# Feed-forward and output projections at 256 tokens: one 512-column and one 256-column matmul per weight tile, and rope tiles of 128 rows

## The edit

In the stages with 256 tokens whose weights are the stationary operand (output projection of RG-LRU, second feed-forward, output projections of the second block) the hi and the lo half of the input lie side by side in one tile. One matmul of 512 columns multiplies the rounded weight tile w_hi with both; it fills a whole bank, x_hi's part in columns 0 to 255 and x_lo's part in 256 to 511. The matmul with w_lo stays, at 256 columns, into 0 to 255. The two halves of a bank are added when it is read: for a residual by a second VectorE add, for gate and up by a ScalarE copy of the first half and a VectorE add of the second, ahead of the scaling with the norm. The stages hold (4 x 4 x 8 + 2 x 11 x 4 x 8 + 2 x 4 x 4 x 11 + 2 x 4 x 4 x 8) x 2 = 2880 weight tiles. The projections into the second block and all stages with 272 tokens keep their three matmuls. In the attention heads the rope tiles are cleared in partitions 0 to 63 once, and their matmuls take 128 rows.

```diff
@@ -139,8 +139,8 @@
         h = sb("h", [P, KD, T])
-        x_hi = sb("x_hi", [P, KD, T], F32R)
-        x_lo = sb("x_lo", [P, KD, T], F32R)
+        x_hl = sb("x_hl", [P, 2, KD, T], F32R)
+        x_hi, x_lo = x_hl[:, 0, :, :], x_hl[:, 1, :, :]
         raw = sb("raw", [P, RAW, SLOT])
@@ -171,8 +171,8 @@
         with ExitStack() as s:
-            hid_hi = sb("hid_hi", [P, KH, T], F32R, s)
-            hid_lo = sb("hid_lo", [P, KH, T], F32R, s)
+            hid_hl = sb("hid_hl", [P, 2, KH, T], F32R, s)
+            hid_hi, hid_lo = hid_hl[:, 0, :, :], hid_hl[:, 1, :, :]
             sil = sb("sil", [P, 2, T], F32, s)
@@ -380,6 +386,10 @@
+        def both_halves(b):
+            return ps[:, b, :].rearrange("p (h t) -> p h t", h=2)
         def chunk_at(t, c):
@@ -491,6 +501,20 @@
+            def use_slot_both(n, rn, kn, k0, a_hl, banks, first, last, at_chunk=None):
+                pe.wait_ge(lo_made, n + 1 + 4 * rn)
+                hi, lo = slot_view(w_hi, n % 2, kn, 256), slot_view(w_lo, n % 2, kn, 256)
+                for k in range(kn):
+                    if at_chunk is not None:
+                        at_chunk(k0 + k)
+                    for m, b in enumerate(banks):
+                        c = slice(P * m, P * m + P)
+                        pe.matmul(both_halves(b), hi[:, k, c], a_hl[:, :, k0 + k, :], start=first and k == 0, stop=False)
+                        mm = pe.matmul(ps[:, b, 0:SEQ], lo[:, k, c], a_hl[:, 0, k0 + k, :], start=False,
+                                       stop=last and k == kn - 1)
+                mm.then_inc(slot_done, 1)
             def bank(b, n=T, rows=slice(0, P)):
@@ -518,6 +542,23 @@
+            def turn_both(place, rn, kn, a_hl, at_chunk=None, behind=None):
+                for i in range(4):
+                    x, last = i % 2, i >= 2
+                    if not last:
+                        pair_wait(x, place.p[x] + rn)
+                    use_slot_both(place.n + i, rn, kn, kn * last, a_hl, (2 * x, 2 * x + 1), not last, last,
+                                  at_chunk if x == 0 else None)
+                    if behind and i in behind:
+                        behind[i]()
+            def turns_both(place, count, kn, a_hl, at_chunk=None, behind=None, add=0):
+                turn_both(place, add, kn, a_hl, at_chunk, behind)
+                with pe.Fori(1, count) as r:
+                    turn_both(place, r + add, kn, a_hl)
             def sum_squares(nm, blocks, tokens, b=4, sym=0):
@@ -530,7 +571,7 @@
             xh, xl = x_hi[:, :, :], x_lo[:, :, :]
-            swap_top = tab[64:P, TC["swap"][0]:TC["swap"][1]]
+            swap = tb("swap")
@@ -542,8 +583,9 @@
             pe.wait_ge(tables_in, 16)
+            pe.wait_ge(rope_padded, 4)
             pe.wait_ge(pair_free[0], 3)
-            pe.matmul(bank(6), swap_top, kr_raw[64:P, :], start=True, stop=True).then_inc(kr_rot, 1)
+            pe.matmul(bank(6), swap, kr_raw[:], start=True, stop=True).then_inc(kr_rot, 1)
@@ -566,7 +608,7 @@
                 pe.wait_ge(qr_out, hs + 1 + 2 * r)
-                pe.matmul(bank(1), swap_top, qr_raw[64:P, :], start=True, stop=True).then_inc(q_rot, 1)
+                pe.matmul(bank(1), swap, qr_raw[:], start=True, stop=True).then_inc(q_rot, 1)
                 for k in range(4):
@@ -589,7 +631,7 @@
                     pe.matmul(out, qn[:, u, q0:q0 + P], kn[:, u, 0:keys], start=True, stop=False)
-                    mm = pe.matmul(out, qr[64:P, q0:q0 + P], kr[64:P, 0:keys], start=False, stop=True)
+                    mm = pe.matmul(out, qr[:, q0:q0 + P], kr[:, 0:keys], start=False, stop=True)
                 mm.then_inc(ms_made, 1)
@@ -640,13 +682,17 @@
                 for half in range(2):
-                    turns(up_place(f, half), FT, 8, x_hi[:, :, 0:tokens], x_lo[:, :, 0:tokens], tokens,
-                          normed(nm) if half == 0 else None,
-                          {1: lambda: sum_squares(nm, 8, tokens)} if half == 0 else None)
+                    chunk_wait = normed(nm) if half == 0 else None
+                    behind = {1: lambda: sum_squares(nm, 8, tokens)} if half == 0 else None
...
                         pe.wait_ge(hid_ready, FT * (2 * f + half) + k // 2 + 1)
-                    turns(down_place(f, half), 4, 11, hid_hi[:, :, 0:tokens], hid_lo[:, :, 0:tokens], tokens, hidden)
+                    if tokens == SEQ:
+                        turns_both(up_place(f, half), FT, 8, x_hl[:, :, :, 0:SEQ], chunk_wait, behind)
+                        turns_both(down_place(f, half), 4, 11, hid_hl[:, :, :, 0:SEQ], hidden)
+                        continue
+                    turns(up_place(f, half), FT, 8, xh, xl, T, chunk_wait, behind)
+                    turns(down_place(f, half), 4, 11, hid_hi[:, :, :], hid_lo[:, :, :], T, hidden)
@@ -680,7 +726,7 @@
                 return at_chunk
-            turns(LWO, 4, 8, x_hi[:, :, 0:SEQ], x_lo[:, :, 0:SEQ], SEQ, split_pairs(0))
+            turns_both(LWO, 4, 8, x_hl[:, :, :, 0:SEQ], split_pairs(0))
             ffn(1, N_FFN1, SEQ)
@@ -813,7 +859,7 @@
                         pe.wait_ge(sp_ready, 8 + k // 2 + 1 + 8 * layer)
-                turns(after(B2, 2 * UNITS), 4, 8, xh2, xl2, SEQ, last_unit, add=rl)
+                turns_both(after(B2, 2 * UNITS), 4, 8, x_hl[:, :, :, 0:SEQ], last_unit, add=rl)
@@ -1006,6 +1052,23 @@
                         return one
+                    def read_both(r):
+                        def one(x):
+                            done = base - 2 * FT + r + 1
+                            act.wait_ge(slot_done, place.n + x + 3 + 4 * r)
+                            if x == 0:
+                                act.activation(sil[:, :, 0:SEQ], ps[:, 0:2, 0:SEQ], ACT.Copy).then_inc(gate_out, 1)
+                                return
+                            act.activation(gated[:, :, 0:SEQ], ps[:, 2:4, 0:SEQ], ACT.Copy).then_inc(up_out, 1)
+                            act.wait_ge(gate_scaled, done)
+                            act.activation(sil[:, :, 0:SEQ], sil[:, :, 0:SEQ], ACT.Silu).then_inc(sil_made, 1)
+                            act.wait_ge(gated_made, base + r + 1)
+                            act.activation(hid_hi[:, bass.ds(2 * r, 2), 0:SEQ], gated[:, :, 0:SEQ],
+                                           ACT.Copy).then_inc(hidhi_made, 1)
+                        return one
+                    if tokens == SEQ:
+                        read_out = read_both
                     if half == 0:
@@ -1282,12 +1345,15 @@
-            def add_residual(place, tokens, nm=None, add=0, sym=0):
+            def add_residual(place, tokens, nm=None, halves=0, add=0, sym=0):
...
                         hv = h[:, bass.ds(4 * r + 2 * x, 2), T - tokens:T]
+                        if tokens == SEQ:
+                            dve.tensor_tensor(hv, ps[:, 2 * x:2 * x + 2, SEQ:2 * SEQ], hv, ALU.add).then_inc(halves_added, 1)
+                            dve.wait_ge(halves_added, 8 * halves + 2 * r + x + 1 + 8 * sym)
                         dve.tensor_tensor(hv, ps[:, 2 * x:2 * x + 2, 0:tokens], hv, ALU.add).then_inc(pair_free[x], 1)
@@ -1298,9 +1364,9 @@
-            def rest_of_residual(place, width, tokens, nm, tail, begin=1, add=0, sym=0):
-                ro = add_residual(place, tokens, nm, add, sym)
+            def rest_of_residual(place, width, tokens, nm, tail, halves, begin=1, add=0, sym=0):
+                ro = add_residual(place, tokens, nm, halves, add, sym)
                 for r in range(begin, 1):
@@ -1308,9 +1374,9 @@
-            def into_norm(place, width, nm, gain, tokens, begin=0):
-                ro = add_residual(place, tokens, nm)
+            def into_norm(place, width, nm, gain, tokens, begin=0, halves=0):
+                ro = add_residual(place, tokens, nm, halves)
@@ -1337,6 +1403,8 @@
             dve.memset(ones[:], 1.0).then_inc(ones_made, 1)
+            for t in (kr_raw, kr, qr_raw, qr):
+                dve.memset(t[0:64, :], 0.0).then_inc(rope_padded, 1)
             clear(N_MIX0)
@@ -1436,14 +1504,32 @@
                                 dve.wait_ge(slot_done, place.n + 3 + 4 * r)
+                                if tokens == SEQ:
+                                    dve.wait_ge(gate_out, base - 2 * FT + 1 + r)
+                                    dve.tensor_tensor(sil[:, :, 0:SEQ], ps[:, 0:2, SEQ:2 * SEQ], sil[:, :, 0:SEQ],
+                                                      ALU.add).then_inc(pair_free[0], 1)
+                                    dve.wait_ge(rstd_made, nm.n0 + 1)
+                                    dve.wait_ge(pair_free[0], place.p[0] + 1 + r)
+                                    dve.tensor_tensor(sil[:, :, 0:SEQ], sil[:, :, 0:SEQ], rms(SEQ),
+                                                      ALU.mult).then_inc(gate_scaled, 1)
+                                    return
                                 dve.wait_ge(rstd_made, nm.n0 + 1)
...
                             dve.wait_ge(slot_done, place.n + 4 + 4 * r)
```

(29 more changed lines are left out.)

## The program it belongs to

```python
SEQ, N_META, D_MODEL, D_FF = 256, 16, 2048, 5632
def swiglu(h, w_gu, w_down):
    g, u = jnp.split(h @ w_gu, 2, axis=-1)
    return (jax.nn.silu(g) * u) @ w_down
def mla_mixer(h, w_in, q_norm, kv_norm, w_uq, w_ukv, w_o):
    ...
    q_rope = apply_rope(q_rope, cos[:, None, :], sin[:, None, :])
    k_rope = apply_rope(k_rope, cos, sin)
    ...
        scores = (jnp.einsum('bqhd,bkhd->bhqk', qn, k_nope)
                  + jnp.einsum('bqhd,bkd->bhqk', qr, k_rope)).astype(jnp.float32) * scale
    ...
    return out @ w_o
def rglru_mixer(h, w_in, ...):
    ...
    return (hs.astype(h.dtype) * yb) @ w_o
def first_block(...):
    ...
    for layer in range(DEPTH):           # layer 0: MLA, layer 1: RG-LRU
        ...
        h = h + mix
        h = h + swiglu(rms_norm(h, norm_ffn[layer]), ffn_w_gu[layer], ffn_w_down[layer])
    h = rms_norm(h, norm_final)
    return h[:, N_META:]
def second_block(...):
    for layer in range(DEPTH):
        h = rms_norm_2(x, norm_gain[layer])
        proj = jnp.einsum('bsd,dc->bsc', h, w_in[layer].astype(jnp.float32))
        ...
        x = x + jnp.einsum('bsc,cd->bsd', y, w_out[layer].astype(jnp.float32)).astype(x.dtype)
    return x
```

## Where the time went without the edit

| what | value |
|---|---|
| median of 3 runs | 3385.11 us (3383.5 to 3388.04) |
| the profiled execution's own time | 3381.43 us, span 3379.6 us |
| granted TensorE clock | 0.989 of full |
| TensorE busy | 3274.5 us, 97% of the span, 26274 matmuls |
| VectorE busy | 1806.5 us, 53% |
| ScalarE busy | 1519.2 us, 45% |
| DMA queues | 52% of 16 engines, 161 GB/s read |
| chain that ended last | PE 90%, DVE 4%, ACT 4%, issue 2% |
| line L488 (all the large products) in that chain | 80% |

### Its profile

How to read it: one execution, slowest core, us unless ns; L and a number is a source line. 1 busy time by engine, 2 the same in 40 slices (tenths; PEclk the granted TensorE clock), 3 DMA queues, 4 the chain that set the end, 5 groups by cost and what they waited for, 6 DMA issues and landing times.

```text
span 3379.6 us, 61516 instructions
## 1 busy us (share of the span) xinstructions
PE 3274.5 (97%) x26274; PEld 3172.2 (94%) x26274; DVE 1806.5 (53%) x1616; ACT 1519.2 (45%) x1577; POOL 0.2 (0%) x4
## 2 busy tenths in 40 slices
PE   7999999999999999899999999979999998999998
PEld 7778999999999999899999999979999998999998
DVE  5555554544544467655554455455565455556554
ACT  4444433333333366644333333345555544545553
POOL 0000000000000000000000000000000000000000
PEclk9999999999999999999999999989999999999999
DMA  5224555654556555455565555635555545555543
GB/s 182 71 71 138 174 174 178 196 171 159 174 176 192 158 174 168 148 189 181 191 201 177 175 187 195 202 114 149 155 159 152 148 151 147 152 162 159 155 136 125
DMA packets 532001, 546.33 MB, mean 162 GB/s; under 512 B 8208, under 2 KB 530704, under 8 KB 530704
## 3 DMA queue, kind: packets, MB, share of 16 engines
q1 hardware_dynamic: 531856, 544.21, 51.9%
HBM read 542.08 MB, written 2.10 MB: 161 GB/s over the span
## 4 chain that ended last, share of the span: by engine, by line
PE 90%; DVE 4%; ACT 4%; issue 2%; DMA 0%; DVEq 0%; ACTq 0%
PE ps L488 80%; ACT w_hi L825 2%; DVE w_lo L1226 1%; PE ps L591 1%; PE ps L592 1%; PE ps L572 1%; PE ps L750 1%; PE ps L565 1%; PE ps L742 1%; PE ps L712 1%; PE ps L733 0%; DVE xn L1251 0%; DVE x_lo L1247 0%; PE ps L758 0%; PE ps L706 0%
## 5 line engine op out<-in xcount | busy, mean ns | idle before, releaser
L1226 DVE TENSOR_TENSOR w_lo<-raw,w_hi 128x2048 fp32r<-128x2048 f32 (+3 forms) x505 | 1174.4, 2326 | 1343.7 <-ACT w_hi L825 1343.1
L488 PE MATMUL ps<-x_hi,w_hi 128*128 128x256 f32 (+1 forms) x6032 | 1720.3, 285 | 50.7 <-DVE x_lo L1247 25.6
L488 PE MATMUL ps<-x_lo,w_hi 128*128 128x256 f32 (+1 forms) x6032 | 1708.4, 283 | 0.0
L488 PE MATMUL ps<-x_hi,w_lo 128*128 128x256 f32 (+1 forms) x6032 | 1703.4, 282 | 0.0
L825 ACT ACTIVATE w_hi<-raw 128x2048 fp32r<-128x2048 f32 (+3 forms) x505 | 979.7, 1941 | 1232.3 <-PE ps L488 1174.5
L488 PEld LDWEIGHTS ps<-x_hi,w_hi 128*128 128x128 f32 x6032 | 1139.9, 189 | 66.1 <-DVE w_lo L1226 21.4
L488 PEld LDWEIGHTS ps<-x_lo,w_hi 128*128 128x128 f32 x6032 | 1137.8, 189 | 4.9 <-issue 4.8
L488 PEld LDWEIGHTS ps<-x_hi,w_lo 128*128 128x128 f32 x6032 | 1137.9, 189 | 0.0
L488 PE MATMUL ps<-hid_hi,w_hi 128*128 128x272 f32 (+1 forms) x1408 | 400.9, 285 | 2.6 <-DVE sil L1440 2.6
L488 PE MATMUL ps<-hid_hi,w_lo 128*128 128x272 f32 (+1 forms) x1408 | 401.0, 285 | 0.0
L488 PE MATMUL ps<-hid_lo,w_hi 128*128 128x272 f32 (+1 forms) x1408 | 399.4, 284 | 0.0
(11 more groups left out here) (240 smaller groups left out, 2166.8 us busy)
## 6 DMA issues: line engine op xcount, KB each, us to landing
raw<-ffn_w_gu_dram SPq DMA_DIRECT2D x176, 1024.0 KB, 5.0
raw<-w_in_dram SPq DMA_DIRECT2D x128, 1024.0 KB, 5.5
raw<-ffn_w_down_dram SPq DMA_DIRECT2D x64, 1408.0 KB, 6.6
raw<-w_out_dram SPq DMA_DIRECT2D x32, 1024.0 KB, 5.4
raw<-lru_w_in_dram SPq DMA_DIRECT2D x24, 1024.0 KB, 5.5
raw<-mla_w_o_dram SPq DMA_DIRECT2D x16, 1024.0 KB, 5.7
raw<-lru_w_o_dram SPq DMA_DIRECT2D x16, 1024.0 KB, 5.7
raw<-lru_y_gates_dram SPq DMA_DIRECT2D x8, 1280.0 KB, 5.6
```

The costliest lines, as they stand in the source:

```text
L488: mm = pe.matmul(out, l, r, start=first and k == 0 and i == 0, stop=last and k == kn - 1 and i == 2)
L1226: dve.tensor_tensor(w_lo[:, n % 2, 0:width], raw[:, n % RAW, 0:width], w_hi[:, n % 2, 0:width].bitcast(F32), ALU.subtract).then_inc(lo_mad ...
```

## Measured

The edit hardly moved the run time (-0.3%).

The change takes 3373.97 us (median of 9 runs, 3372.13 to 3376.71) against 3383.86 us before (median of 9 runs, the three of the table above and six more): a ratio of 0.997, 95% interval 0.996 to 0.998, so about 10 us faster. 3350 us was forecast: the direction is right, the size is less than a third. The profiled execution's span is 3374.9 us at a granted clock of 0.989, the same clock as before.

What follows compares the result with a forecast made beforehand. The prediction took TensorE to set the end, with 90% of the chain that ended last. From 3385 us it took 20 for wide matmuls, added 10 for read-out and took 25 for rope: 3350 us, range 3316 to 3374.

Steps and rivals of the forecast that it cites:

- The rope term: Attention heads: 128-row rope matmuls remove eight height changes of 0.2 us in each of 16 heads, saving 25 us.
- The wide matmul term: 256-token stages: one 512-column matmul replaces two of 256 in each of 2,880 weight tiles, saving 7 ns a tile, 20 us.
- The read-out term: Extra VectorE pass per bank pair: perhaps 0.2 us in each of 22 gate/up turns; with residual adds and stage ends, 10 us lost.
- The rival for a slower kernel: Columns cost the same, 64/128-row cost stays, longer VectorE and ScalarE chain stalls turns by 0.8 us: about 3405 us; slower 0.05.
- the height gap: Attention heads: fp32 pairs take 0.42 us where 64 and 128 rows alternate, 0.22 otherwise; the slower case has this stay.

## Looking back

### Why the prediction was right in its direction and wrong in its size

The forecast was 3350 us, 35 us less than before, from three terms: 20 us saved by wide matmuls, 10 us lost by the longer read-out, 25 us saved by the rope tiles. The measured gain is 10 us. The direction was right only because of the rope tiles: the forecast had the wide matmuls and their read-out together 10 us faster, and by themselves they made the kernel 18 us slower (3405.2 us against 3386.7 us).

**The main cause.** Reading a bank in two halves costs most of what the rope tiles give, and the wide matmul saves almost nothing. With the longer read-out and the old matmuls the kernel took 3380.2 us, and without that read-out 3358.5 us: 21.7 us. Two places pay it. With the next slot's rounding put ahead of the copies of hid_hi and hid_lo in the gate/up turns, and nothing else changed, the kernel took 3364.9 us, 9 us less than the change's 3374.0. With the second add into the residual left out it took 3361.2 us, 13 us less. The two together are 22 us; they were not tried in one kernel, but with the whole longer read-out left out the change took 3353.8 us, 20 us less (23 when each is taken from the kernel before of its own session).

**The rope term (25 us) was right.** The forecast read from the profile before that a pair of fp32 records of 128 columns takes 0.22 us between others of its height and 0.42 where 64 and 128 rows alternate, and counted eight such gaps in each of 16 heads. After, a head takes 11.17 us for 12.69, 1.52 us less where 1.6 were counted, and the stage behind the heads starts 23.8 us earlier. The rope part alone took 3358.5 us against 3386.7 us. (The gaps between the 64-row transposes and the first score stayed, and they had not been counted.)

**The wide matmul term (20 us) failed.** 256 columns took 117 ns, 106.7 of them for columns at 2.4 GHz, and 272 columns took 125.2 ns. The forecast named two explanations: a fixed cost of 10.8 ns a matmul (31 us) or a cost per column (nothing), and said that the profile spoke for the second, 0.46 ns a column in both cases. It then took a value between them, 7 ns a tile, for which no row stood. In the change 512 columns take 230 ns, 0.45 ns a column. In gate/up turns without the longer read-out 64 tiles took 22.40 us instead of 22.45, 0.8 ns a tile; in the down projections 352 tiles took 123.23 us instead of 124.74, 4.3 ns a tile. With 0.8 ns for the 2176 tiles outside the down projections and 4.3 ns for the 704 in them that makes an estimate of 4.8 us. The whole kernel with wide matmuls and no longer read-out took 3353.8 us against 3358.5 us with narrow ones, 4.7 us, though the intervals of these two overlap. The term is thus about 5 us instead of 20. Why the down projections gain more a tile stays open. The matmuls of the forget gate, whose stationary tiles are 8 or 16 columns wide, came every 0.116 us with 256 columns in the kernel before, so the time above 106.7 ns did not hang on the width of the stationary tile.

In the Trainium skill, "TensorE: Matmul & The Clock Gate", section "Back-to-back issue gap", the isolated gap of a single matmul is N/2.4 + 2.5 ns. By that rule one matmul less a tile saves its fixed part of 2.5 ns, an estimate of 7 us for 2880 tiles. This case's trace agrees in that the fixed part is small (0.8 to 4.3 ns a tile), but not in the gap itself: 117 ns at 256 columns and 230 at 512, where the rule gives 109 and 216. The measurement decides.

**The read-out term (10 us) was half of the truth.** For the gate/up turns the forecast saw the right chain, with 0.68 us of slack for one more pass of 0.7 us, and guessed 0.2 us a turn as what was left over. The turns grew from 22.45 to 22.88 us, 0.4 us in each of 22, or 9 us. The pass was sized right: it adds 0.71 us (the two VectorE passes on gated start at 1624.62 and 1625.33). The slack was not. The forecast took the slot as due at 1716.05, when ScalarE started the next w_hi, but TensorE had started it at 1715.85, in its timeline before:

```profile
1715.85 0.28 PE L488 MATMUL ps<-x_hi,w_hi 128*128 128x256 f32 x1
```

w_lo ended at 1715.37, so the slack was 0.48 us, and the slot now starts 0.33 us late. TensorE, once it has stood still, then starts with a matmul that takes 0.50 us instead of 0.39 and delays the next by 0.1 us, which the forecast did not have. That is the 0.4 us.

The other stages were charged with what was left of the 10 us, 5 to 6, with no wait followed, and they cost 13. In the two traces with and without the second add, the difference is 3 us in the output projection of RG-LRU, 1 in the down projections, and 4 and 5 in the two layers of the second block. In an output projection the added pass makes TensorE's next slot late at both pairs of a turn. At the first pair w_hi, w_lo and two adds follow the end of a slot. At the second, ScalarE's square stands ahead of the next w_hi and waits for the second add, so square, w_hi, w_lo, add and add form a loop of 6.23 us against a slot of 5.6 us. A turn takes 23.4 us instead of 22.4.

**The rival for a slower kernel** was half right: columns cost the same in a wide matmul, and the longer chain stalls turns, by 0.4 and not by 0.8 us. It failed in the height gap, which did go away.

### What to carry to other kernels

Where TensorE already takes its columns back to back, merging two matmuls into one of twice the columns gives only the fixed part of the pitch; get that part from two column counts in the trace (117 ns at 256 and 125 at 272 are one cost per column), and take the result even when a hope stands against it. Before work is added to an engine that is half idle, follow each loop of waits that passes through it, with what stands in the order of the other engines, and compare the loop with the slot that it must fit in: one more pass of 0.7 us per pair of banks on VectorE, which was 53% busy, cost 22 us. Read slack against the start of the work that waits, here TensorE's first matmul of the slot, and not against the start of something that follows the end of the slot before. If such a pass can't be left out, put the rounding that TensorE waits for ahead of the copies that nobody needs yet, which gave back 9 us here. fp32 matmuls of 64 and 128 rows that alternate cost 0.2 us at each change, and padding them to one height with zeros cost no time that shows here.

### What the runs showed of the hardware

- An fp32 matmul of 64 rows among ones of 128 rows cost 0.2 us at each change of height: 0.63 us for the 256-column pair of records before, 0.43 us with both at 128 rows; 24 us in 16 heads. The 64 rows lay in partitions 64 to 127, and height and place were not tried apart.
- fp32r matmuls cost 0.45 to 0.46 ns a column at 256, 272 and 512 columns at the full granted clock, above the 0.417 ns of 2.4 GHz; whether the rest is in the reads from SBUF was not tried and stays open.
- TensorE's first matmul after a wait of 0.2 to 0.4 us took 0.50 us (512 columns) against 0.39 us in a row, and the next one started 0.33 instead of 0.23 us after it.
